# Feed-forward weight blocks fetched two per transfer, in rows of 16 KB instead of 8 KB

**Trace summary.** One profiled execution on the slowest core, in us unless ns is written; L12 is line 12 of the kernel. 1 busy time (PEld: TensorE's weight loads), 2 busy tenths in 40 slices (PEclk: granted clock), 3 DMA queues, 4 the chain that ended last, 5 costly groups with the idle time before them and its releaser, 6 DMA issues.

```text
span 961.2 us, 10775 instructions; the slowest of 8 cores (955.3 to 961.2 us)
## 1 busy us (share of the span) xinstructions
PE 840.9 (87%) x3838; PEld 554.8 (58%) x3838; DVE 845.8 (88%) x1086; ACT 581.8 (61%) x843; POOL 11.4 (1%) x7
## 2 busy tenths in 40 slices
PE   4857878996998799979999799998987999889987
PEld 1635556784565377968875455555544555545553
DVE  5799898899899799978889799988889988878888
ACT  2311213644544555547677599887776877977774
POOL 0000000000000000000000000000004000000000
PEclk9978999998998999989999899999999999999999
DMA  8999999999999999999999999999999999999993
GB/s 274 335 335 330 332 337 341 338 337 338 341 341 334 342 338 311 326 345 324 328 341 342 341 327 342 346 336 334 343 346 328 344 343 340 337 343 342 338 329 130
DMA packets 46782, 317.11 MB, mean 330 GB/s; under 512 B 5285, under 2 KB 5607, under 8 KB 10244
## 3 DMA queue, kind: packets, MB, share of 16 engines
q1 hardware_dynamic: 45506, 311.32, 95.6%
q10 hardware_dynamic: 1223, 5.11, 1.6%
HBM read 315.62 MB, written 0.52 MB: 329 GB/s over the span
## 4 chain that ended last, share of the span: by engine, by line
DVE 40%; DMA 39%; PE 12%; ACT 5%; issue 4%; SPq 0%; ACTq 0%; DVEq 0%
DMA ring<-w_stream 34%; DVE wL L881 15%; PE ps L1188 12%; DVE ring L889 11%; DVE wLmore L881 5%; DMA ring<-w_ada_t 4%; ACT wH L607 3%; DVE tmp L931 1%; DVE uL L936 1%; DVE zL L1067 1%; DVE yc L1165 1%; DVE yc L1171 1%; ACT u2f L824 1%; DVE wsum L1033 0%; DVE prod L1179 0%
## 5 line engine op out<-in xcount | busy, mean ns | idle before, releaser
L881 DVE TENSOR_TENSOR wL<-ring,wH 128x1024 fp32r<-128x1024 f32 (+1 forms) x230 | 268.4, 1211 | 56.8 <-ACT wH L607 56.2
L607 ACT ACTIVATE wH<-ring 128x1024 fp32r<-128x1024 f32 (+1 forms) x230 | 230.9, 1045 | 118.9 <-DMA ring<-w_stream 106.4
L889 DVE CUSTOM_DVE_ANT_0 ring<-ring,csil 128x2048 f32<-128x2048 f32 x96 | 217.9, 2285 | 15.2 <-ACT csil L598 9.3
L1188 PE MATMUL ps<-uH,wH 128*128 128x512 f32 x208 | 88.9, 427 | 46.0 <-DVE uL L936 31.1
L881 DVE TENSOR_TENSOR wLmore<-ring,wHmore 128x1024 fp32r<-128x1024 f32 x68 | 85.2, 1302 | 9.6 <-ACT wHmore L607 9.3
L1188 PE MATMUL ps<-uL,wH 128*128 128x512 f32 x208 | 87.4, 420 | 0.0
L1188 PE MATMUL ps<-uH,wL 128*128 128x512 f32 x208 | 87.2, 419 | 0.0
L881 DVE TENSOR_TENSOR wLmore<-more,wHmore 128x1024 fp32r<-128x1024 f32 x64 | 75.1, 1221 | 5.8 <-ACT wHmore L607 5.7
L610 ACT ACTIVATE uH<-tmp,mod 128x512 fp32r<-128x512 f32 x16 | 11.6, 723 | 110.4 <-DVE tmp L931 110.4
L1188 PEld LDWEIGHTS ps<-uH,wH 128*128 128x128 f32 x208 | 41.0, 197 | 64.6 <-issue 35.8
L1188 PE MATMUL ps<-wHmore,u2H 128*66 128x512 f32 x176 | 72.1, 410 | 6.1 <-DVE wLmore L881 6.1
(11 more groups left out here) (230 smaller groups left out, 1493.8 us busy)
## 6 DMA issues: line engine op xcount, KB each, us to landing
ring<-w_stream SPq DMA_DIRECT2D x137, 1024.0 KB, 16.2
ring<-w_ada_t SPq DMA_DIRECT2D x96, 1024.0 KB, 11.8
more<-w_stream SPq DMA_DIRECT2D x48, 1024.0 KB, 20.8
ring<-w_first SPq DMA_DIRECT2D x8, 912.0 KB, 11.4
xk<-x_t SPq DMA_DIRECT2D x16, 256.0 KB, 11.3
xn<-x_nat ACTq DMA_DIRECT2D x4, 1024.0 KB, 11.7
ring<-w_stream SPq DMA_DIRECT2D x8, 512.0 KB, 19.9
out<-outf SPq DMA_DIRECT2D x2, 256.0 KB, 2.0
```

Source lines behind the costliest of these rows:

```text
L607: A_(split_half(i)[0][:, 0:size], raw, ACT.Copy).then_inc(S["w_hi"], 1)
L881: V.tensor_tensor(lo[:, 0:size], raw, hi[:, 0:size].bitcast(F32), ALU.subtract)\
L889: V.tensor_tensor_reduce(out=slot[:], in0=slot[:], in1=csil[:], scale=1.0, scalar=0.0, op0=ALU.mult, op1=ALU.add, accum_out=mod[:, i:i + 1])\
L1188: return nc.tensor.matmul(out_, lhsT, rhs, start=first, stop=last, skip_group_check=True)
```

**Old kernel.**

- Median of 3 runs: 962.88 us (961.87 to 963.07)
- Profiled execution: 963.01 us; span of its slowest core 961.2 us (core 7; all cores 955.3 to 961.2 us)
- PE busy: 840.9 us, 87% of the span
- DVE busy: 845.8 us, 88%
- ACT busy: 581.8 us, 61%
- DMA: 317.11 MB, 46,782 packets, mean 330 GB/s
- Chain that ended last: DVE 40%, DMA 39%, PE 12%, ACT 5%
- `ring<-w_stream`: 137 transfers of 1,024 KB, median 16.2 us from issue to landing
- `more<-w_stream`: 48 transfers of 1,024 KB, median 20.8 us

**Reference program.**

```python
mod = jax.nn.silu(c) @ w_ada[layer] + b_ada[layer]          # 2048 x 12288
u = x * (1.0 + sc1) + sh1
y = token_mixer(u, ...)                                     # w_in, attention, w_out
x = layer_norm(DEEPNORM_ALPHA * x + (1.0 + g1) * y, ...)
u = x * (1.0 + sc2) + sh2
h = u @ w_up                                                # 2048 x 11264
y = conv_b + sum(conv_w[j] * hp[:, j:j + S, :] for j in range(3))
a, g = split(y)
y = (silu(g) * a) @ w_down                                  # 5632 x 2048
x = layer_norm(DEEPNORM_ALPHA * x + (1.0 + g2) * y, ...)
```

**Patch.** Blocks 169 to 276, 108 of the feed-forward blocks, are stored in pairs in a new input (`w_pairs`): a row of a pair is 16 KB, with the rows 17,152 bytes apart. One transfer of 2 MB fetches a pair into a double slot (`duo`, four of them, over the eight slots). It is issued once the second of its two slots is free, and both blocks of it are ready when the whole transfer has landed. The eight blocks before them and the last sixteen stay single. The ring slots are put in another order in memory, so that two neighbours in the order of use lie side by side; `csil` moves behind the ring, and the first `more` slot lies over it, so its first transfer waits for the last product with `csil` and not for the end of the token mixer.

```diff
+SINGLES = 16
+PAIR_FROM, PAIR_TO = FFN_BLOCK + RING + MORE, len(RING_BLOCKS) - SINGLES
+
+
+def paired(n):
+
+    return PAIR_FROM <= n < PAIR_TO
+
+
+def pair_head(n):
+
+    return n - (n - PAIR_FROM) % 2 if paired(n) else n
...
-        seen[s] = seen.get(s, 0) + 1
-        count.append(seen[s])
+        head = slots[pair_head(n)]
+        seen[head] = seen.get(head, 0) + (pair_head(n) == n)
+        count.append(seen[head])
...
-    ring = [sb(f"ring{s}", [P, SLOT], F32) for s in range(RING)]
+    ring_at, turn = used[0], FFN_BLOCK % RING
+    used[0] += RING * SLOT * 4
+    ring = [sb(f"ring{s}", [P, SLOT], F32, at=ring_at + (s - turn) % RING * SLOT * 4) for s in range(RING)]
+    csil = sb("csil", [P, D], F32)
     wH = [sb(f"wH{s}", [P, HALF], F32R) for s in range(W_RING)]
     wL = [sb(f"wL{s}", [P, HALF], F32R) for s in range(W_RING)]
-    csil = sb("csil", [P, D], F32)
...
-    ring += [over(f"more{s}", [P, SLOT], F32, 8 * s) for s in range(MORE)]
+    ring += [sb("more0", [P, SLOT], F32, at=ring_at + RING * SLOT * 4)]
+    ring += [over(f"more{s}", [P, SLOT], F32, 8 * s - 8) for s in range(1, MORE)]
+    duo = [sb(f"duo{s}", [P, 2 * SLOT], F32, at=ring_at + 2 * s * SLOT * 4) for s in range(3)]
+    duo += [over("duo3", [P, 2 * SLOT], F32, 0)]
...
-        return w_stream[i - KT // 2][:, 0:SLOT], SLOT
+        if paired(BLOCK_AT[item]):
+            return w_pairs[(BLOCK_AT[item] - PAIR_FROM) // 2][:, 0:2 * SLOT], 2 * SLOT
+        i -= KT // 2 + (PAIR_TO - PAIR_FROM if BLOCK_AT[item] >= PAIR_TO else 0)
+        return w_stream[i][:, 0:SLOT], SLOT
+
+    def duo_at(n):
+
+        return duo[(n - FFN_BLOCK) % (RING + MORE) // 2]
...
-        return landed[SLOTS[n]], 16 * SLOT_COUNT[n]
+        return landed[SLOTS[pair_head(n)]], 16 * SLOT_COUNT[n]
...
-        slot = ring[SLOTS[BLOCK_AT["w", h // 2]]]
+        n = BLOCK_AT["w", h // 2]
+        slot = ring[SLOTS[n]]
+        if paired(n):
+            side = (n - PAIR_FROM) % 2 * SLOT
+            slot = duo_at(n)[:, side:side + SLOT]
...
+                if pair_head(n) != n:
+                    continue
+                last = n + 1 if paired(n) else n
+                if BEFORE[last] is not None:
+                    sp.wait_ge(*freed(RING_BLOCKS[BEFORE[last]]))
+                elif SLOTS[n] == RING:
+                    sp.wait_ge(S["ada_dot"], len(ADA_ORDER))
                 elif SLOTS[n] >= RING:
                     sp.wait_ge(S["y_step"], 8)
                 source, size = block_source(item)
-                if n < len(RING_BLOCKS) - LATE:
+                if paired(n):
+                    sp.dma_start(duo_at(n)[:], source).then_inc(landed[SLOTS[n]], 16)
...
-    w_stream = spaced(w_stream.reshape(-1, P, SLOT))
+    w_stream = w_stream.reshape(-1, P, SLOT)
+    start, end = len(w_stream) - len(RING_BLOCKS) + PAIR_FROM, len(w_stream) - SINGLES
+    w_pairs = np.zeros(((end - start) // 2, P, 2 * SLOT + PITCH - SLOT), f32)
+    w_pairs[:, :, 0:2 * SLOT] = w_stream[start:end].reshape(-1, 2, P, SLOT).transpose(0, 2, 1, 3)\
+        .reshape(-1, P, 2 * SLOT)
+    w_stream = spaced(np.concatenate([w_stream[:start], w_stream[end:]]))
```

More of the change, by code:

```diff
@@ L344, with build @@
 ADA_RANK = {i: r for r, i in enumerate(ADA_ORDER)}
-def build(nc, x_t, x_nat, c_in, pos_rows, w_first, w_stream, w_ada_t, w_gate, vec, tok_rows, span_win,
+def build(nc, x_t, x_nat, c_in, pos_rows, w_first, w_stream, w_pairs, w_ada_t, w_gate, vec, tok_rows, span_win,
           win_mask, band_bias, eye, ln_sel, ln_rows, gnorm_rows, out):
@@ L550, in _ @@
                 n = BLOCK_AT[item]
-                if BEFORE[n] is not None:
-                    sp.wait_ge(*freed(RING_BLOCKS[BEFORE[n]]))
+                if pair_head(n) != n:
[5 more added lines that the diff above has]
+                    sp.wait_ge(S["ada_dot"], len(ADA_ORDER))
                 elif SLOTS[n] >= RING:
@@ L555, in _ @@
                 source, size = block_source(item)
-                if n < len(RING_BLOCKS) - LATE:
+                if paired(n):
+                    sp.dma_start(duo_at(n)[:], source).then_inc(landed[SLOTS[n]], 16)
+                elif n < len(RING_BLOCKS) - LATE:
                     sp.dma_start(ring[SLOTS[n]][:, 0:size], source).then_inc(landed[SLOTS[n]], 16)
@@ L1611 @@
     shared = {"c_in": np.ascontiguousarray(np.asarray(c).reshape(1, D)), "w_first": w_first, "w_stream": w_stream,
+              "w_pairs": w_pairs,
               "w_ada_t": w_ada_t, "w_gate": w_gate, "eye": eye, "ln_sel": ln_sel,
@@ L1625 @@
             "vec": own_vec, **own_constants, **shared})
-    order = ("x_t x_nat c_in pos_rows w_first w_stream w_ada_t w_gate vec tok_rows span_win win_mask "
+    order = ("x_t x_nat c_in pos_rows w_first w_stream w_pairs w_ada_t w_gate vec tok_rows span_win win_mask "
              "band_bias eye ln_sel ln_rows gnorm_rows").split()
```

**Effect.** The kernel needs nearly the same time, 0.25% less.

| | before | after |
|---|---|---|
| Median | 962.82 us (18 runs) | 960.42 us (18 runs) |
| Ratio after to before | | 0.9975, 95% interval 0.9964 to 0.9987 |
| Profiled execution, spans of the cores | 963.01 us, 955.3 to 961.2 us | 961.34 us, 953.5 to 959.5 us |
| DMA packets, MB | 46,782, 317.11 | 39,006, 317.11 |

The change takes off 2.4 us, a quarter of a per cent. All ratios leave out the runs in which the cores of one die were slowed by a lower clock.

What follows compares the result with a forecast made beforehand. The prediction took the stream of weights to bound the kernel. A gain of 4 us from a faster stream less 1 us for the coarser ring made 3 us, or 959.9 us, with 955.5 to 965.5 us as the range.

Steps and rivals of the forecast that it cites:

- 4 us from a faster stream: Paired feed-forward blocks: half the rows and completion writes for the same bytes gain 4 us, taken below an upper estimate of 7.4.
- 1 us for PE's catching up behind a coarser ring: Paired blocks: ScalarE and VectorE get work in lumps of four halves; PE, busy 92% of the time, catches up, costing 1 us.
- The stream of weights bounds the kernel here: From 600 to 880 us the DMA engines are always occupied at 340 GB/s; the 108 blocks take 333 us.
- A packet costs 15.3 ns beside its bytes: Two earlier stretches give 15.3 ns per packet; halving 144 packets a block saves at most 7.4 us over 108 blocks.
- a limit that they share: All cores stream at 340 GB/s, which longer rows would not lift; a reason to take 4 us, not 7.4.
- About six blocks are in flight: At the coarser ring, transfers wait 20.6 us before landing, at least 8.8, so the DMA engines should not run dry.
- The first extra slot, filled earlier, and the moved tiles: Where these act the stream has no gap, so they are worth nothing.
- The strongest way to the other side: Rate stays 340 GB/s; VectorE lags, as from 700 to 800 us, stream runs dry: 966 us; slower overall had chance 0.22.

**Why the prediction was right, and which of its steps failed.**

The forecast was 959.9 us (955.5 to 965.5) from 962.88 us: 4 us from a faster stream less 1 us for PE's catching up behind a coarser ring. Measured were 960.42 us against 962.82 us, 2.4 us less. The net came out near by luck in part: the gain was larger than taken, 4.2 to 5.2 us, and so was the loss, 2.2 to 3.2 us, which came from a dry stretch that the prediction had ruled out.

The main cause of the gain is the length of the rows in memory: with rows of 16 KB the kernel took 0.9980 of the time before, and with pairs in rows of 8 KB, all else but their distance equal, 1.0034; another distance of the long rows changed nothing (0.9979). The gain is small because the DMA engines run dry for a stretch near 560 us, ahead of the first pair. Four kernels separate the two, as ratios to the kernel before on the same chip (the one at the upper right ran on another chip than the other three):

| | first pair at block 169 | first pair at block 177 |
|---|---|---|
| pairs of 8 KB rows | 1.0034 (1.0017 to 1.0052) | 1.0001 (0.9988 to 1.0015) |
| pairs of 16 KB rows | 0.9980 (0.9966 to 0.9993) | 0.9957 (0.9941 to 0.9973) |

Down each column the long rows bring 5.2 and 4.2 us; along each row the later start of the pairs brings 3.2 and 2.2 us. The upper right kernel has pairs, fewer transfers and fewer completions, but neither long rows nor the dry stretch, and takes the time of the kernel before. The upper row is clear of noise; in the lower row the two intervals overlap, and what speaks for the dry stretch there is also the DMA share from 540 to 580 us, which rose from 0.968 to 0.996.

- *The stream of weights bounds the kernel here; only a faster stream can shorten this much.* Right. With the DMA share at 1.00 in both kernels, the rate on core 7 from 600 to 880 us went from 340 to 344 GB/s. On one chip the bytes moved from 540 to 920 us (means of eight cores) order four kernels as their times do: 127.76 MB and 970.1 us with pairs of 8 KB rows, 128.79 MB and 967.0 us with the moved tiles alone, 128.98 MB and 965.65 us with the whole change, 129.23 MB and 963.4 us with the first sixteen blocks single.
- *A packet costs 15.3 ns beside its bytes, so pairs save at most 7.4 us; I take 4 us.* The direction was right, and 7.4 us held as a bound; the 4 us was a guess below it, and the two pairs of kernels put the term at 4.2 and 5.2 us. The same working on core 7 from 600 to 880 us, 95.19 MB in 13,106 packets before and 96.20 MB in 6,664 after, gives about 7.2 ns for a packet, an estimate from one execution of each, or 3.5 us for the 108 blocks. Nothing was seen of the saved completions, an eighth of the saved rows in number: with only the completions and the number of transfers halved the ratio was 1.0001 (0.9988 to 1.0015), which leaves room for at most 1.2 us, so most of the gain belongs to the rows. Longer rows are also fewer data packets, half as many; which of the two it is no run separates. The rates agree roughly: as means of eight cores from 620 to 820 us, 341.5 GB/s with 16 KB and 337.8 with 8 KB in pairs, 1.1%, which on 333 us of stream is 3.7 us.
- *All cores run at the same 340 GB/s, which looks like a limit that they share and that longer rows would not lift.* It was a reason to take less. The rate did lift with the rows, so 340 GB/s was no fixed limit. In the Trainium skill, the page "DMA: Bandwidth & Descriptors" (section Bandwidth) puts the HBM side at about 358 GB/s for each core when both cores of a pair stream; the 344 GB/s here lie below it, as did the 340. The same section says that joining consecutive descriptors into one packet is only worth it for descriptors of at most 256 bytes. The runs here did something else, they made the rows themselves longer, and from 8 to 16 KB that brought about 1% of the rate.
- *About six blocks are in flight and the DMA engines should not run dry.* This is the step that failed. It leaned on the median landing time of 20.6 us for all transfers from 500 to 900 us. Where the pairs begin the ring is not that full: in the kernel before, the transfers issued from 560 to 563 us landed after 10.8 to 11.7 us, three to four blocks in flight, and only those from 700 to 800 us had a median of 20.1 us. And in the layer norm VectorE frees no slot for 13 us. Before, one block could still be issued at its start, at 545.7 us; the first pair had to wait for two slots, until 559.1 us, and the DMA share from 560 to 565 us on core 7 fell from 1.00 to 0.76, as a mean of eight cores to 0.90. By the kernels in which the pairs start eight blocks later, that costs 2.2 to 3.2 us, where the sum had nothing for it.
- *Work comes in lumps of four halves, and PE must catch up: 1 us.* No such cost shows: with pairs of 8 KB rows and no dry stretch the ratio is 1.0001. Its interval, 0.9988 to 1.0015, is too wide to rule out 1 us.
- *The first extra slot, filled earlier, and the moved tiles are worth nothing.* Right: with these alone the ratio is 1.0001 (0.9987 to 1.0016).
- *The strongest way to the other side: the rate stays at 340 GB/s and the stream runs dry where VectorE falls behind, as from 700 to 800 us.* The rate did not stay. The dry stream was real, but its place was another. From 700 to 800 us VectorE was busy for 92.24 of 100 us and the DMA share stayed at 1.00; it ran dry in the layer norm, where VectorE does other work.

Open remains how bytes turn into time; they account for less of it than the ratios show. From 540 to 580 us the whole change moved 13.07 MB for each core and the kernel with sixteen single blocks 13.36 MB, and 0.29 MB are 0.9 us at 340 GB/s, against 2.2 us in the ratios, whose intervals are 1.3 to 1.5 us to each side. That the rate is lower for some 40 us behind the gap (334.7 against 344.0 GB/s from 580 to 620 us, 1.1 us of bytes) may be a part; no run shows it. Another part may lie in the means. They are of eight cores, while the time is that of the slowest, and the gap is not the same on all. In the profiled execution of the repeated change the slowest core, 1, had the largest gap (965.1 us; share 0.92 from 540 to 580 us and 0.43 from 560 to 565 us), so 3.2 us without work there against 1.3 us in the mean; with the rows 17,920 bytes apart it was core 4 (965.4 us; share 0.94), whose clock was also lower there (0.925). That isn't so in every kernel: with pairs of 8 KB rows the slowest core, 7 (967.9 us), had one of the smallest gaps (0.97), and core 1 is the slowest also in the two kernels on that chip that have no gap.

**What to carry to other kernels.**

When a stream has the DMA engines fully occupied, look at bytes per contiguous row before looking at the number of transfers: here the row length was worth half a per cent of the time, the number of transfers nothing beyond the noise of 0.15%. A coarser ring is judged by the one place where the consumer stops freeing slots and by what must be issued just ahead of it; look for the longest wait of the issuing queue and the landing times at that place, not their median over the whole stream. A chain of waits that moves from the DMA to PE should be read beside the granted clock of that core first.

**What the runs showed of the hardware.**

- Rows of 16 KB against 8 KB, at an equal number of transfers and completions, on eight cores at once: 341.5 against 337.8 GB/s for each core, and 965.65 against 970.1 us.
- Halving the transfers and their completions at 8 KB rows, with no dry stretch: 1.0001 (0.9988 to 1.0015) in time.
- Rows of 16 KB 17,152 or 17,920 bytes apart: ratios of 0.9980 and 0.9979.
- Behind the gap in the stream, the rate was lower for some 40 us with the DMA engines fully occupied: 334.7 GB/s from 580 to 620 us in the repeated change, against 344.0 in the kernel on the same chip whose first sixteen blocks are single, and 340.7 with the moved tiles alone. Cores with hardly a gap of their own had the lower rate too (core 4: share 0.99 from 540 to 580 us, then 336 GB/s), so the cause stays open.
